# Level decays by constant 0/1 products on TensorE instead of subtractions on VectorE

## What was changed

Seven constant matrices `span1` to `span7` of 128 x 128 zeros and ones are added. PE multiplies the log forget values by them (two products per level, two levels at a time) into PSUM bank 2, so that the sum arrives with the sign already right for both halves. ACT takes one exponential per level over all 256 columns, from PSUM. `decays`, its buffers `dl`, and the copy `bT` of the cumulative sums are gone. The pairs for levels 1 and 2 are issued ahead of the product of level 0, those for 3 and 4 ahead of level 2's, and so on.

```diff
--- before.py
+++ after.py
@@ -93,6 +93,11 @@
         f[f"up{v}"] = gt & same
     f["sum0"] = np.repeat(((r >= 32) & (r < HALF))[:, None], P, 1)
     f["sum1"] = np.ones((P, P))
+    for j in range(1, 8):
+        size = 1 << j
+        mid = r // size * size + size // 2 - 1
+        s_, t_, m_ = r[:, None], r[None, :], mid[None, :]
+        f[f"span{j}"] = ((t_ > m_) & (s_ > m_) & (s_ <= t_)) | ((t_ <= m_) & (s_ > t_) & (s_ <= m_))
     gamma = 1.0 - 2.0 ** (-5.0 - np.arange(H))
     lg = np.log(gamma)
     for v, same, n in ((0, same0, 32), (1, np.ones((P, P), bool), P)):
@@ -300,10 +305,8 @@
         split = ch([4, 4 * P // 2])
         QL = [split[:, i, :].rearrange("p (g e n) -> p g e n", g=2, e=2) for i in range(2)]
         KL = [split[:, 2 + i, :] for i in range(2)]
-        bT = ch([2 * P])
         expb = ch([2 * P])
         kex = ch([256])
-        dl = [ch([2 * P]) for _ in range(2)]
         E = [ch([2 * P]) for _ in range(2)]
         sig = [ch([256]) for _ in range(2)]
         kA = [ch([256]) for _ in range(2)]
@@ -545,7 +548,7 @@
         x_qf, x_qf_at = sem("x_qf"), steps(T_all)
         x_split = sem("x_split")
         x_qkde, x_qkde_at = sem("x_qkde"), steps(T_all)
-        x_dl, x_dl_at = sem("x_dl"), steps(EXPS)
+        x_dl, x_dl_at = sem("x_dl"), steps([k for k in EXPS if k[1] % 2])
         x_E, x_E_at = sem("x_E"), steps(EXPS)
         x_ql, x_ql_at = sem("x_ql"), steps(EXPS)
         x_lv, x_lv_at = sem("x_lv"), steps(LEV)
@@ -911,6 +914,15 @@
                         for i in range(4):
                             o = tr(bank(7, P * i, P), oT[:, P * i:P * (i + 1)], C("ident"))
                         o.then_inc(x_oh, 1)
+
+                    def decay_sums(t, js):
+                        for j in js:
+                            k = (t, j)
+                            if EXPS.index(k) >= 2 and EXPS[EXPS.index(k) - 2][0] == t:
+                                pe.wait_ge(x_E, x_E_at[t, js[0] - 1])
+                            for g in range(2):
+                                o = mm(bank(2, 256 * (1 - j % 2) + P * g, P), lfA[t % 2][:, g * P:(g + 1) * P], C(f"span{j}"), start=True, stop=True)
+                        o.then_inc(x_dl, 1)
 
                     for t in T_all:
                         v0 = "0" if t == 0 else "1"
@@ -954,6 +966,8 @@
                                 keys, queries, n_ = KL[j % 2], QL[j % 2], P // 2
                             if pos >= 3:
                                 pe.wait_ge(x_cp, x_cp_at[levels[pos - 3]])
+                            if j in (0, 2, 4, 6) and j + 1 <= len(levels) - 2:
+                                decay_sums(t, [i for i in (j + 1, j + 2) if i <= len(levels) - 2])
                             for g in range(2):
                                 o = mm(bank(level_bank(k), 2 * n_ * g, 2 * n_), keys[:, g * P:(g + 1) * P],
                                        queries[:, g].rearrange("p e n -> p (e n)"), start=True, stop=True)
@@ -1341,7 +1355,6 @@
                         if t >= 1:
                             act.wait_ge(x_s, x_s_at[t - 1])
                             act.wait_ge(x_su, x_su_at[t - 1])
-                        nc.scalar.copy(bT, bank(0, 0, 256)).then_inc(act_own, one_more(own))
                         A(expb, bank(0, 0, 256), ACT.Exp).then_inc(act_own, one_more(own))
                         A(kex, bank(0, 256, 256), ACT.Exp).then_inc(x_eb, 1)
                         follow(2 * FILL_FRONT)
@@ -1362,14 +1375,10 @@
                         levels = [k for k in LEV if k[0] == t]
                         exps = levels[2:]
                         for i, k in enumerate(exps):
-                            half = (1 << k[1]) // 2
-                            act.wait_ge(x_dl, x_dl_at[k])
+                            act.wait_ge(x_dl, x_dl_at[t, k[1] - 1 + k[1] % 2])
                             if i >= 2:
                                 act.wait_ge(x_ql, 3 * x_ql_at[exps[i - 2]])
-                            dv = dl[k[1] % 2].rearrange("p (b i s) -> p b i s", i=2, s=half)
-                            ev = E[k[1] % 2].rearrange("p (b i s) -> p b i s", i=2, s=half)
-                            A(ev[:, :, 0], dv[:, :, 0], ACT.Exp, scale=-1.0).then_inc(act_own, one_more(own))
-                            A(ev[:, :, 1], dv[:, :, 1], ACT.Exp).then_inc(x_E, 1)
+                            A(E[k[1] % 2], bank(2, 256 * (1 - k[1] % 2), 256), ACT.Exp).then_inc(x_E, 1)
                             follow(FILL_LEVEL)
                             if i == 0 and t >= 1:
                                 take_heads(t - 1)
@@ -1618,17 +1627,8 @@
                         levels = [k for k in LEV if k[0] == t]
                         exps = levels[2:]
 
-                        def decays(k):
-
-                            size = 1 << k[1]
-                            bv = bT.rearrange("p (b s) -> p b s", s=size)
-                            V.tensor_tensor(dl[k[1] % 2].rearrange("p (b s) -> p b s", s=size), bv,
-                                            bv[:, :, size // 2 - 1:size // 2].broadcast_to([P, 2 * P // size, size]), ALU.subtract).then_inc(x_dl, 1)
-
                         search(2)
                         dve.wait_ge(x_eb, x_eb_at[t])
-                        decays(exps[0])
-                        decays(exps[1])
                         dve.wait_ge(x_qke, x_qke_at[t])
                         dve.wait_ge(x_zero, x_zero_at[t])
                         dve.wait_ge(dve_own, own[0])
@@ -1666,8 +1666,6 @@
                                     r = slice(HD * e, HD * e + HD)
                                     V.tensor_tensor(QL[k[1] % 2][r, :, e, :].rearrange("p g (b i) -> p g b i", i=size // 2),
                                                     cut_(QKA[:, 0])[r, :, :, size // 2:], cut_(E[k[1] % 2])[r, :, :, size // 2:], ALU.mult).then_inc(x_ql, 1)
-                                if i + 2 < len(exps):
-                                    decays(exps[i + 2])
                                 take(levels[i + 1])
                                 if i == 1 and t >= 1:
                                     head_squares(t - 1)
```

## What the kernel has to compute

```python
def _gla(q, k, v, logf, s0, block):
    # S_t = diag(exp(logf_t)) S_{t-1} + k_t v_t^T ,  o_t = S_t^T q_t, block by block
    def step(S, inp):
        qb, kb, vb, gb = (t.astype(f32) for t in inp)
        b = jnp.cumsum(gb, axis=1)
        inter = jnp.einsum('bthk,bhkv->bthv', qb * jnp.exp(b), S)
        decay = jnp.exp(jnp.where(causal, b[:, :, None] - b[:, None, :], -jnp.inf))
        att = jnp.einsum('bthk,bshk,btshk->bhts', qb, kb, decay)
        intra = jnp.einsum('bhts,bshv->bthv', att, vb)
        b_end = b[:, -1]
        S_new = jnp.exp(b_end)[..., None] * S + jnp.einsum(
            'bshk,bshv->bhkv', kb * jnp.exp(b_end[:, None] - b), vb)
        return S_new, inter + intra
```

## The kernel as it stood

| | before |
|---|---|
| time, median of 3 | 2413.16 us |
| profiled execution: its time / its span | 2415.18 / 2413.4 us |
| mean granted TensorE clock | 0.931 |
| busy: PE, PEld, DVE, ACT, POOL | 2159.6, 1290.9, 1446.0, 649.2, 259.7 us |
| 263 to 537.1 us (recurrence, layer 0; 274.1 us): PE, DVE, ACT busy; clock | 216.23, 233.40, 87.74; 0.88 |
| 1476 to 1741.9 us (recurrence, layer 1; 265.9 us): PE, DVE, ACT busy; clock | 208.18, 231.78, 88.66; 0.90 |
| 1604.3 to 1638.6 us (a tile with steps 132 wide; 34.3 us): PE, DVE busy; clock | 21.16, 29.77; 0.80 |
| 1671.37 to 1706.3 us (a tile with steps 512 wide; 34.9 us): PE, DVE busy; clock | 31.21, 30.80; 1.00 |

### One profiled run, no edit

One profiled execution on the slowest core, in us unless ns is written; L12 is line 12 of the kernel. 1 busy time (PEld: TensorE's weight loads), 2 busy tenths in 40 slices (PEclk: granted clock), 3 DMA queues, 4 the chain that ended last, 5 costly groups with the idle time before them and its releaser, 6 DMA issues. The chain is left out here.

```text
span 2413.4 us, 27568 instructions
## 1 busy us (share of the span) xinstructions
PE 2159.6 (89%) x10002; PEld 1290.9 (53%) x10002; DVE 1446.0 (60%) x3157; ACT 649.2 (27%) x1486; POOL 259.7 (11%) x364
## 2 busy tenths in 40 slices
PE   4999876789998999999969998768899989999998
PEld 3534445544445776764444344555444457777643
DVE  3368588888944754541134677888899267444321
ACT  3351323321102223321144503323311122333211
POOL 0000333321000000001100004233210000000011
PEclk9999987899997789999979999879999967899999
DMA  8101220213213002213341111212132120022143
GB/s 286 56 26 69 81 85 29 75 44 116 83 38 71 12 5 84 73 44 132 131 172 53 59 62 54 81 41 75 50 106 83 42 58 14 3 86 71 44 157 124
DMA packets 151110, 179.39 MB, mean 74 GB/s; under 512 B 71312, under 2 KB 106640, under 8 KB 150704
## 3 DMA queue, kind: packets, MB, share of 16 engines
q1 hardware_dynamic: 122912, 140.23, 18.4%
q10 hardware_dynamic: 28064, 37.38, 4.4%
HBM read 120.25 MB, written 67.22 MB: 78 GB/s over the span
## 5 line engine op out<-in xcount | busy, mean ns | idle before, releaser
L822 PE MATMUL ps<-wring,xnT_arena 128*128 128x512 f32 (+2 forms) x2304 | 933.2, 549 | 0.0
L822 PEld LDWEIGHTS ps<-wring,xnT_arena 128*128 128x128 f32 x2304 | 424.3, 197 | 383.7 <-issue 365.4
L1562 DVE TENSOR_SCALAR_CACHE_REDUCE arena<-arena,theta 32x1056 bf16<-32x1056 f32 x496 | 458.9, 978 | 2.2
L1159 PE MATMUL ps<-wring,arena 128*128 128x512 f32 x576 | 251.8, 596 | 0.0
L1775 DVE TENSOR_REDUCE small<-ps 128x1 f32<-128x192 f32 (+9 forms) x148 | 114.1, 771 | 142.9 <-PE ps L1093 140.7
L1159 PEld LDWEIGHTS ps<-wring,arena 128*128 128x128 f32 x576 | 109.2, 192 | 131.2 <-issue 131.2
L1459 ACT ACTIVATE arena<-ps,small 128x192 f32<-128x192 f32 (+9 forms) x148 | 111.0, 750 | 215.9 <-DVE small L1775 215.5
L1091 PE MATMUL ps<-xnT_arena,arena 128*128 128x64 f32 (+4 forms) x336 | 123.5, 500 | 20.0 <-DVE xnT_arena L1201 18.9
L1237 ACT COPY arena<-ps 128x512 f32<-128x512 f32 (+2 forms) x108 | 55.1, 510 | 313.0 <-PE ps L822 287.2
L958 PE MATMUL ps<-arena 128*128 128x128 f32 x488 | 90.1, 313 | 45.8 <-DVE arena L1667 45.6
L1130 PE MATMUL ps<-xnT_arena 128*128 128x64 f32 (+1 forms) x720 | 126.7, 324 | 0.7 <-issue 0.7
(11 more groups left out here) (241 smaller groups left out, 2555.6 us busy)
## 6 DMA issues: line engine op xcount, KB each, us to landing
projected<-arena ACTq DMA_DIRECT2D x130, 256.0 KB, 2.0
wring<-in_w_in SPq DMA_DIRECT2D x16, 1024.0 KB, 8.2
arena<-residual SPq DMA_DIRECT2D x30, 512.0 KB, 4.9
o_bc<-projected SPq DMA_DIRECT2D x36, 384.0 KB, 3.6
wring<-in_w_in SPq DMA_DIRECT2D x6, 2048.0 KB, 8.8
arena<-projected SPq DMA_DIRECT2D x18, 512.0 KB, 5.2
residual<-arena SPq DMA_DIRECT2D x18, 512.0 KB, 2.6
wring<-in_w_out SPq DMA_DIRECT2D x8, 1024.0 KB, 6.0
```

Source lines behind the costliest of these rows:

```text
L822: o = mm(bank(pbank(k), 0, w_), xnT[:, c, t * P:(t + 1) * P], w, start=(c == 0), stop=(c == CH - 1))
L1159: o = mm(bank(4 - 4 * (t % 2) + half), yT[t % 2][:, c, :], wring[:, c * D + 512 * half:c * D + 512 * half + 512], start=(c == 0), stop=(c ...
L1562: V.tensor_scalar(cmp_out[r, (i % 2) * WMAX:(i % 2) * WMAX + uw[u]], score[u][r], th_, 0.0, op, ALU.add, accum_out=into[r, i:i + 1]).then_ ...
```

## A guess before measuring

TensorE and VectorE were taken to share the limit in the recurrence. Per layer, wide tiles +12.5 us, narrow tiles -1.5 us and tile starts -1 us made net +10 us, +20 us in all: 2433 us, between 2402 and 2452 us.

## Measured

The edit cost 1.4% of the run time.

The changed kernel took 2452.28 us (median of 4 runs, 2449.96 to 2456.43), the kernel before, measured beside it, 2417.38 us: a ratio of 1.0142 (95% interval 1.0111 to 1.0173), some 35 us slower. The profiled executions have spans of 2448.2 and 2413.4 us, which is +34.8 us.

The account below looks back on a forecast made before the run.

Parts of the forecast that it names:

- A pair takes 0.44 us of TensorE: Recurrence levels: each new pair of products should take 0.44 us of TensorE, seven pairs 3.1 us per tile.
- TensorE never waits where the steps are 512 wide: Recurrence, 512-wide projection steps: a level begins every 2.16 us and TensorE never waits.
- Wide tiles lengthen by 2.3 us each: About 5.5 wide tiles per layer: 3.1 us of pairs less up to 1 us of waits, +12.5 us per layer.
- Narrow tiles gain 0.5 us each: About 3.5 narrow tiles per layer: removed subtractions, mostly eaten by half-clock pairs, give -0.5 us each, -1.5 us.
- The missing copy shortens a tile's start by up to 0.2 us: Start of each recurrence tile: without the copy at most 0.2 us shorter, -1 us per layer.
- If busier levels keep the clock up: Narrow tiles at full clock gain 3 us each, wide ones up to 1 us: 2400 us; faster by over 0.5%: 0.16.

## Looking back

### Why the prediction was wrong: the direction held, the size came out too small

The main cause of the slowdown is the time of the 244 added products on TensorE, which in the levels of a wide tile (projection steps 512 columns wide) was already busy for 20.3 of 20.7 us. Added alone to the kernel before, read by nobody, they lengthened the two recurrence stages (nine tiles in each of two layers) by 37.8 us; with 174 of them left out of the changed kernel the stages fell by 23.9 us and the kernel from 1.0142 to 1.0030 of before. What DVE gives back is less: with the subtractions alone left out the stages shrank by 21.5 us. The whole change made the stages 32.2 us longer and the kernel 35 us slower, 2452 us. The forecast was 20 us slower, 2433 us, from 2402 to 2452, so the time lies just outside. The levels of a wide tile in the kernel before (columns: stretch, length, then busy us of TensorE, of its weight loads, of VectorE, ScalarE and GpSimd, the granted clock, DMA share, GB/s):

```profile
1662.70:1683.40 20.70, 20.28 (x74) 11.44 (x75) 17.00 (x39) 8.60 (x26) 8.76 (x11) 1.00 0.10 38
```

Point by point:

- "A pair takes 0.44 us of TensorE": right. In the changed kernel a pair in a wide tile starts 0.44 us before the level's own (537.55 and 537.99 us in the trace).
- "TensorE never waits where the steps are 512 wide": right for the tile that was read, the last of a layer, and for the first. In the other three wide tiles of a layer TensorE was idle for 0.4 to 2.0 us among the levels.
- "Wide tiles lengthen by 2.3 us each": right for the sum, not tile by tile. With 3.1 us of products and up to one microsecond of waits to be removed, the last three tiles of a layer grew by 3.7, 2.5 and 3.0 us (means of both layers), the first two by 2.6 and 0.9. Only the second tile lost waits, 2.0 us to 0.8. In the last three TensorE's idle time among the levels was 0.4, 1.0 and 0.0 us before and 1.2, 1.2 and 0.0 us after. Two operations of GpSimd, of 1.30 us each or a little more, rotate the next tile in the middle of the levels. Before, in such a tile, a subtraction, which no product waited for at once, stood beside them:

```profile
1671.17 1.30 POOL L1849 TENSOR_TENSOR arena<-o_bc,cf 128x512 f32<-128x512 f32 x1
1671.37 1.38 DVE L1625 TENSOR_TENSOR arena<-arena 128x256 f32<-128x256 f32 x1
1672.42 1.46 POOL L1850 TENSOR_TENSOR arena<-o_bc,cf 128x512 f32<-128x512 f32 x1
```

  With the subtractions gone, the same two operations stretched DVE's two query products instead, and TensorE stood waiting for them:

```profile
527.17 1.30 POOL L1847 TENSOR_TENSOR arena<-o_bc,cf 128x512 f32<-128x512 f32 x1
527.26 2.62 DVE L1667 TENSOR_TENSOR arena<-o_bc,arena 64x128 f32<-64x128 f32 x2
...
528.43 1.30 POOL L1848 TENSOR_TENSOR arena<-o_bc,cf 128x512 f32<-128x512 f32 x1
...
529.94 0.71 PE L972 MATMUL ps<-arena 128*128 128x128 f32 x4 [1.20 <-DVE arena L1667]
```

  The two products take 0.60 us where GpSimd is still (at 1779.68 us in the same trace), and 2.62 us here; all 244 of them take 101.6 us against 93.6 us before. The Trainium skill, "SBUF — State Buffer", section "Who interferes with whom", says that a tensor_tensor of DVE with both inputs in SBUF contends with reads of GpSimd, and that the pair of ports is a lock and not a shared rate. The trace agrees that they contend, 2.62 us against 0.60, about as long as the two GpSimd operations together; it doesn't show whether by a lock.
- "Narrow tiles gain 0.5 us each": this is the step that failed. The three tiles whose projection steps are mostly 132 wide grew by 0.4, 0.6 and 1.2 us (means of both layers), where a gain of 0.5 us each was forecast. The sum took the removed subtractions as time that DVE would give back, less slow products on TensorE, and did not ask what the exponential waits for now. Before, DVE made the difference for level j + 2 right behind the queries of level j, so the exponential was ready early: DVE waited 3.8 us for exponentials in the whole kernel, in 4 waits ahead of its key products:

```profile
L1664 DVE TENSOR_TENSOR arena<-o_bc,arena x122: 270/292/841, 266.6 to 1746.5; 128x128 f32<-128x128 f32 x122
...
  ACT arena L1372: 3.8, 4
```

  Now the sums for levels j + 1 and j + 2 stand on TensorE behind its wait for the queries of level j, and then come the sums, the exponential and the keys, one after the other: DVE waits 117.6 us for exponentials. One round of it in a narrow tile after:

```profile
1600.43 2.14 DVE L1667 TENSOR_TENSOR arena<-o_bc,arena 64x128 f32<-64x128 f32 x2
...
1602.62 2.08 PE L924 MATMUL ps<-cf,arena 128*128 128x128 f32 x8 [2.18 <-DVE arena L1667]
...
1604.49 1.06 PE L972 MATMUL ps<-arena 128*128 128x128 f32 x4
...
1604.73 0.38 ACT L1381 ACTIVATE arena<-ps 128x256 f32<-128x256 f32 x1 [5.23 <-PE ps L924]
...
1605.15 0.29 DVE L1664 TENSOR_TENSOR arena<-o_bc,arena 128x128 f32<-128x128 f32 x1 [2.12 <-ACT arena L1381]
```

  With the products left unread and the subtractions left out, so that nothing waits for the sums, the three narrow tiles of the second layer took 101.5 us together, against 102.7 us before: -0.4 us each, close to the forecast. The changed kernel took 105.3 us for them, 1.3 us more each than with nothing waiting. In the two wide tiles behind them the tie made no difference: 75.2 us without it and 75.3 us with it, against 68.6 us before. In the first layer the same three numbers are 101.3, 103.5 and 105.3 us. Over both stages the kernel with the tie was 8.6 us longer than the one without, which still has the copy and the split exponentials. Issuing the sums ahead of the wait for the level's queries, and not behind it, gave 6.2 us of the stages back, and that kernel took 1.0089 of before; neither amount is far above the 5.0 us by which the two stages of the kernel before, the same code, differ from each other.
- "The missing copy shortens a tile's start by up to 0.2 us": right, and 0.1 us where it shows (2.49 to 2.39 us from the copy of the queries to the first product of a wide tile).
- Not in the sum: the constants. 448 KB more of them put the first tile 1.7 us later.
- "If busier levels keep the clock up": it did rise, in the stages from 0.89 and 0.91 to 0.94, and with that 122 pairs at 0.44 us (53.7 us) raised TensorE's busy time by only 40.6 us. It was not enough to turn the result. The 2400 us named for this case don't follow from its own terms either: 5.5 wide tiles longer by 2.1 us, 3.5 narrow ones shorter by 3 us and 1 us at the starts come to nothing in a layer, so to 2413 us.

Sorted by tiles, means of both layers: the wide ones with tile 0 gave +13 us per layer where +12 us was forecast (the shorter start included), the narrow ones with tile 2, where the steps turn from wide to narrow, +3.4 us where -2 us was. The latter are 11 of the 12 us that the forecast of the stages lacks. With the products unread and the subtractions left out they gave -2 us, as forecast, though tile 2 swung from -3.0 us in one layer to +2.0 us in the other, and the wide ones with tile 0 +14 us.

Left open: outside the two stages, where the kernels have the same code but for the constants, the eight profiled executions took 1809.3 to 1819.4 us, the changed kernel 1819.4 and, run again, 1816.8. The kernel with the earlier sums is 15.2 us shorter in span than the changed one, and only 6.2 us of that is in the stages; what sets the rest is not known.

### What to carry to other kernels

Work moved to an engine that is full in part of a stage costs nearly its whole time there, while what it frees on another engine is worth only the waits that it ends. Measured alone, the added products cost 37.8 us here and the missing subtractions gave 21.5 us. Together they made +24.2 us, not +16.3, since both count the same idle time as theirs. An operation taken away also moves its neighbours: the GpSimd operations that had stood beside a subtraction then stood beside the products that TensorE waits for. Ask of every value whose producer moves not only what it costs but from when it can be made: a value that was ready two levels ahead and now stands in another engine's queue behind that engine's own wait has joined the loop. The sums come two levels at a time into one bank here; the Trainium skill, "PSUM — Partial Sum Buffer", section "PSUM bank collisions raise a hardware error", says that TensorE may not write a bank while ScalarE reads it. By that, one half of the bank can't be filled while the exponential reads the other; no run here shows it.

### What the runs showed of the hardware

TensorE's busy time was not fixed by its work. With the same 244 products it was 519.4 us in the two stages of the changed kernel (granted clock 0.94), 525.0 us with the sums issued ahead of the wait (0.93 and 0.92), 522.6 us with the products unread and the subtractions left out (0.92), and 527.2 us with the products alone added (0.90 and 0.92). So a microsecond of wait removed gave back less than a microsecond: with the earlier sums the waits fell by 10.4 us and the stages by 6.2 us. In the narrow tile of the rows above TensorE was idle for 2.18 us; the two pairs behind that took 1.87 us from their start to that of the next products (1602.62 to 1604.49 us), at a granted clock of 0.50, the lower of its two levels. Two pairs at a granted clock of 1.00 took 0.90 us (1783.18 to 1784.08 us in the same trace).
